# Input sums at the FFN's entry shared between VectorE and GpSimd, and a new order of the operand splits in each FFN block

## The edit

At the entry the low parts and sums of tiles 5 and 7 go to VectorE; GpSimd keeps tile 6. GpSimd makes the late part of XS4 ahead of a weight sum, and the high part of XS2's late columns is made ahead of XS3's early ones. In every block: the low part of P2's left operand is made after the sums and the square that the sample product reads; the difference q21 comes before the sample's addition; the first addition of P2 comes after the low part of P6's left operand; ScalarE makes P6's left operand ahead of its right one; GpSimd makes the low part of P2's right operand ahead of a weight sum.

```diff
 phase_f2_gps
-            for q in (5, 6, 7):
-                c = pair(q)
+            c = pair(6)
...
+        def sums(dve, q):
+            c = pair(q)
+            dve.wait_ge(f_high, high_made(q))
+            dve.tensor_tensor(XL[:, 4:8, 1, c], x22[:, :, c], XHf[:, 4:8, 1, c], ALU.subtract).then_inc(norm_split, 1)
+            dve.wait_ge(f_taken, NTILE + through(q))
+            dve.wait_ge(norm_split, low_made((q, "low")))
+            dve.tensor_tensor(XS3[:, :, c], x22[:, :, c], x12[:, :, c], ALU.subtract).then_inc(norm_split, 1)
+            dve.wait_ge(norm_split, low_made((q, "T3")))
+            dve.tensor_tensor(XS1[:, :, c], x12[:, :, c], x11[:, :, c], ALU.subtract).then_inc(norm_split, 1)
+            dve.wait_ge(norm_split, low_made((q, "T1")))
+            dve.tensor_tensor(XS2[:, :, c], XS3[:, :, c], x11[:, :, c], ALU.add).then_inc(norm_split, 1)
+
+        def last_sum(dve, q):
+            c = pair(q)
+            dve.wait_ge(norm_split, low_made((q, "T2")))
+            dve.tensor_tensor(XS4[:, :, c], x21[:, :, c], XS2[:, :, c], ALU.subtract).then_inc(norm_split, 1)
 phase_f2_dve
             x_taken(dve, 5)
+            sums(dve, 5)
+            last_sum(dve, 5)
             residual_added(dve, 7)
...
             x_taken(dve, 7)
+            sums(dve, 7)
             residual_added(dve, 8)
+            last_sum(dve, 7)
 phase_g_act
                     kept(b, P1, 1)
+                    x_high_part(act, 8)
                     kept(b, P1, 2)
-                    x_high_part(act, 8)
                     kept(b, P1, 3)
-                    sum_high("t3 early", t3h, XS3, EARLY)
                     up_high_part(act, b, P6)
                     sum_high("t2 late", t2h, XS2, LATE)
+                    sum_high("t3 early", t3h, XS3, EARLY)
                     sum_high("t3 late", t3h, XS3, LATE)
...
-                for k in (P6, P7, P4, P5, P3):
+                left_high_part(b, P6)
+                right_high_part(b, P6)
+                for k in (P7, P4, P5, P3):
 phase_g_gps
                 pool.tensor_tensor(sa, a22, a11, ALU.subtract).then_inc(pool_sums, 1)
+                if not b:
+                    pool.wait_ge(norm_split, low_made("T2"))
+                    pool.tensor_tensor(XS4[:, :, LATE], x21[:, :, LATE], XS2[:, :, LATE], ALU.subtract).then_inc(f_split, 1)
...
                 pool.tensor_tensor(a12, a12, sa, ALU.subtract).then_inc(pool_sums, 1)
                 if not b:
                     sum_low("t3 early", t3l, XS3, t3h, EARLY)
-                    pool.wait_ge(norm_split, low_made("T2"))
-                    pool.tensor_tensor(XS4[:, :, LATE], x21[:, :, LATE], XS2[:, :, LATE], ALU.subtract).then_inc(f_split, 1)
...
                 right_low_part(b, P1)
+                right_low_part(b, P2)
                 pool.wait_ge(d_psum, ND * b + 1)
...
-                right_low_part(b, P2)
                 right_low_part(b, P6)
 phase_g_dve
-                left_low_part(b, P2)
                 summed(b, P3, 0)
                 summed(b, P3, 1)
                 hidden_squared(b, "u12 early")
+                left_low_part(b, P2)
                 summed(b, P3, 2)
                 summed(b, P3, 3)
                 hidden_squared(b, "u12 late")
+                dve.wait_ge(u_squared, squared_count(b, "u12 late"))
+                dve.tensor_tensor(q21, q11, q21, ALU.subtract).then_inc(u_added, 1)
                 dve.wait_ge(d_psum, ND * b + 1)
                 dve.tensor_tensor(x1s, x1s, PS[:, 7, 0:256], ALU.add).then_inc(d_taken, 1)
-                dve.wait_ge(u_squared, squared_count(b, "u12 late"))
-                dve.tensor_tensor(q21, q11, q21, ALU.subtract).then_inc(u_added, 1)
...
                 for p in range(4):
                     added(b, P1, p)
-                added(b, P2, 0)
                 left_low_part(b, P6)
-                for p in range(1, 4):
+                for p in range(4):
                     added(b, P2, p)
```

More of the change, by code:

```diff
@@ L2239, in program @@
         EARLY, LATE = slice(0, 3 * P + 16), slice(3 * P + 16, TH)
-        HIGHS = [(q, kk) for q in range(4) for kk in range(2)] + [4, 5, 6, 7, "t2 early", 8, "t3 early", "t2 late", "t3 late",
+        HIGHS = [(q, kk) for q in range(4) for kk in range(2)] + [4, 5, 6, 7, "t2 early", 8, "t2 late", "t3 early", "t3 late",
                                                                  "t4", "t1"]
-        LOWS = [(q, kk) for q in range(4) for kk in range(2)] + [4, "t2 early", 8, "T3", "T1", "T2", "t2 late", "t1"]
-        POOLED = [(q, what) for q in (5, 6, 7) for what in ("low", "T3", "T1", "T2", "T4")] + [
-            "t3 early", "T4", "t3 late", "t4 early", "t4 late"]
+        LOWS = [(q, kk) for q in range(4) for kk in range(2)] + [4] + [(q, what) for q in (5, 7) for what in ("low", "T3", "T1", "T2", "T4")] + [
+            "t2 early", 8, "T3", "T1", "T2", "t2 late", "t1"]
+        POOLED = [(6, what) for what in ("low", "T3", "T1", "T2", "T4")] + ["T4", "t3 early", "t3 late", "t4 early", "t4 late"]
         def high_made(what):
@@ L2379, in phase_f2_gps @@
         def phase_f2_gps(pool):
-            for q in (5, 6, 7):
-                c = pair(q)
[L2382 to L2391, removed]
+            c = pair(6)
+            pool.wait_ge(f_high, high_made(6))
+            pool.tensor_tensor(XL[:, 4:8, 1, c], x22[:, :, c], XHf[:, 4:8, 1, c], ALU.subtract).then_inc(f_split, 1)
+            pool.wait_ge(f_taken, NTILE + through(6))
+            pool.tensor_tensor(XS3[:, :, c], x22[:, :, c], x12[:, :, c], ALU.subtract).then_inc(f_split, 1)
+            pool.wait_ge(norm_split, low_made((2, 1)))
+            pool.tensor_tensor(XS1[:, :, c], x12[:, :, c], x11[:, :, c], ALU.subtract).then_inc(f_split, 1)
+            pool.wait_ge(f_split, pooled((6, "T3")))
+            pool.tensor_tensor(XS2[:, :, c], XS3[:, :, c], x11[:, :, c], ALU.add).then_inc(f_split, 1)
+            pool.wait_ge(f_split, pooled((6, "T2")))
+            pool.tensor_tensor(XS4[:, :, c], x21[:, :, c], XS2[:, :, c], ALU.subtract).then_inc(f_split, 1)
         def residual_added(dve, q):
@@ L2543, in program @@
         HIGH_ORDER = [("up", P1), ("up", P2), ("up", P6), ("up", P7), ("up", P4), ("up", P5), ("left", P1), ("up", P3), ("right", P1),
-                      ("left", P2), ("right", P2)] + [(side, k) for k in (P6, P7, P4, P5, P3) for side in ("right", "left")]
+                      ("left", P2), ("right", P2), ("left", P6), ("right", P6)] + [
+                          (side, k) for k in (P7, P4, P5, P3) for side in ("right", "left")]
         KEPT, KEPT_AS = (P1, P6, P7), {P1: u11, P6: u12, P7: u22}
@@ L2800, in sum_high @@
             def sum_high(what, high, part, c):
[L2801 to L2805, removed]
+                if what == "t2 early":
+                    act.wait_ge(norm_split, low_made((7, "T2")))
+                else:
                     act.wait_ge(norm_split, low_made("T2"))
+                act.wait_ge(f_split, pooled({"t4": "T4", "t1": "t3 late"}.get(what, (6, "T2"))))
                 act.activation(high[:, :, c], part[:, :, c], ACT.Copy).then_inc(f_high, 1)
@@ L2811, in phase_g_act @@
                 last = b == NBLK - 1
-                up_high_part(act, b, P2)
                 if not b:
+                    up_high_part(act, b, P2)
                     squared(act, 8)
@@ L2977, in phase_g_dve @@
                 last = b == NBLK - 1
-                up_low_part(dve, b, P2)
                 if not b:
+                    up_low_part(dve, b, P2)
                     mean_square(dve, 8)
@@ L2982, in phase_g_dve @@
                     dve.wait_ge(f_high, high_made("t2 early"))
-                    dve.wait_ge(f_split, pooled((7, "T4")))
+                    dve.wait_ge(f_split, pooled((6, "T4")))
+                    dve.wait_ge(norm_split, low_made((7, "T4")))
                     dve.tensor_tensor(t2l[:, :, EARLY], XS2[:, :, EARLY], t2h.bitcast(F32)[:, :, EARLY], ALU.subtract).then_inc(norm_split, 1)
@@ L2986, in phase_g_dve @@
                     x_low_part(dve, 8)
+                    dve.wait_ge(f_taken, NTILE + through(8))
                     dve.wait_ge(norm_split, low_made(8))
                     dve.tensor_tensor(XS3[:, :, LATE], x22[:, :, LATE], x12[:, :, LATE], ALU.subtract).then_inc(norm_split, 1)
+                    dve.wait_ge(norm_split, low_made("T3"))
                     dve.tensor_tensor(XS1[:, :, LATE], x12[:, :, LATE], x11[:, :, LATE], ALU.subtract).then_inc(norm_split, 1)
```

## The program it belongs to

```python
x = x + mix @ w_out                          # 1024 wide
u = rmsnorm(x, g_ffn) @ w_up                 # 4096 wide
x = x + jnp.square(jax.nn.relu(u)) @ w_down
```

## Baseline

| what | value |
|---|---|
| time, median of 3 runs | 1500.14 us (1499.92 to 1503.34) |
| time of the profiled execution | 1504.5 us |
| its span in the profile | 1502.7 us |
| TensorE (PE) busy | 1412.1 us, 94% |
| VectorE (DVE) busy | 1020.5 us, 68% |
| GpSimd (POOL) busy | 602.2 us, 40% |
| ScalarE (ACT) busy | 532.2 us, 35% |
| chain that ended last | PE 78%, DVE 11%, issue 6%, ACT 3%, POOL 1% |

### Profiler output for the unedited kernel

How to read it: one execution, slowest core, us unless ns; L and a number is a source line. 1 busy time by engine, 2 the same in 40 slices (tenths; PEclk the granted TensorE clock), 3 DMA queues, 4 the chain that set the end, 5 groups by cost and what they waited for, 6 DMA issues and landing times.

```text
span 1502.7 us, 28686 instructions
## 1 busy us (share of the span) xinstructions
PE 1412.1 (94%) x11826; PEld 1242.5 (83%) x11826; DVE 1020.5 (68%) x1759; ACT 532.2 (35%) x917; POOL 602.2 (40%) x454
## 2 busy tenths in 40 slices
PE   6999999999999889898997999999999999999996
PEld 4989989999998566685777979797988989797984
DVE  6883655568852677664527895958687685958588
ACT  6342322322221567543313333332323333332324
POOL 2121221888710000002218572827456372827453
PEclk9999999999999999999999999999999999999998
DMA  7412103722206732297000322131303122131312
GB/s 210 169 42 61 29 15 62 111 67 75 63 8 216 278 120 71 101 384 258 29 3 29 114 67 104 56 114 41 108 23 128 43 87 84 56 115 43 114 32 116
DMA packets 109811, 144.59 MB, mean 96 GB/s; under 512 B 26738, under 2 KB 78774, under 8 KB 107762
## 3 DMA queue, kind: packets, MB, share of 16 engines
q1 hardware_dynamic: 107618, 138.04, 29.3%
q0 software_dynamic: 2064, 4.72, 0.8%
HBM read 126.31 MB, written 21.14 MB: 98 GB/s over the span
## 4 chain that ended last, share of the span: by engine, by line
PE 78%; DVE 11%; issue 6%; ACT 3%; POOL 1%; DMA 1%; SPq 0%; DVEq 0%; ACTq 0%; POOLq 0%
PE PS L343 7%; PE PS L344 7%; PE PS L345 7%; PE PS L2706 6%; PE PS L2708 6%; PE PS L2707 6%; PE PS L2745 5%; PE PS L2746 5%; PE PS L2747 5%; PE PS L1647 2%; PE PS L1668 2%; PE PS L1687 2%; PE PS L2199 2%; PE PS L2201 2%; PE PS L2200 2%
## 5 line engine op out<-in xcount | busy, mean ns | idle before, releaser
L2745 PE MATMUL PS<-R_wb,R_ua 128*128 128x512 f32 x448 | 178.0, 397 | 10.9 <-DVE R_ua L2951 8.8
L2973 DVE TENSOR_TENSOR R_x<-R_x,PS 128x512 f32<-128x512 f32 x256 | 161.5, 677 | 20.1 <-PE PS L2747 20.1
L2746 PE MATMUL PS<-R_wb,R_ua 128*128 128x512 f32 x448 | 174.7, 390 | 0.0
L2747 PE MATMUL PS<-R_wb,R_ua 128*128 128x512 f32 x448 | 174.6, 390 | 0.0
L2874 POOL TENSOR_TENSOR R_wb<-R_slot,R_wb 128x1024 fp32r<-128x1024 f32 x56 | 146.0, 2607 | 42.0 <-ACT R_wb L2782 42.0
L2623 DVE TENSOR_TENSOR R_wb<-R_slot,R_wb 128x1024 fp32r<-128x1024 f32 x56 | 83.2, 1486 | 98.0 <-ACT R_wb L2617 98.0
L604 POOL TENSOR_TENSOR R_w<-R_wstage,R_w 128x1024 fp32r<-128x1024 f32 x29 | 75.0, 2589 | 176.2 <-ACT R_w L599 176.2
L2782 ACT ACTIVATE R_wb<-R_slot 128x1024 fp32r<-128x1024 f32 x56 | 59.4, 1060 | 240.1 <-PE PS L2747 131.7
L343 PE MATMUL PS<-xn_high,R_w 128*128 128x352 f32 x384 | 125.9, 328 | 3.2 <-ACT R_hscr L733 2.0
L343 PE MATMUL PS<-R_w,xn_low 128*128 128x256 f32 x432 | 125.6, 291 | 0.0
L344 PE MATMUL PS<-xn_low,R_w 128*128 128x352 f32 x384 | 123.2, 321 | 2.2 <-issue 2.2
(11 more groups left out here) (441 smaller groups left out, 3848.3 us busy)
## 6 DMA issues: line engine op xcount, KB each, us to landing
R_slot<-in_w_up SPq DMA_DIRECT2D x32, 512.0 KB, 3.9
R_slot<-in_w_down SPq DMA_DIRECT2D x32, 512.0 KB, 3.3
R_t<-x_sums SPq DMA_DIRECT2D x7, 2112.0 KB, 7.7
R_wstage<-in_w_in SPq DMA_DIRECT2D x28, 512.0 KB, 4.2
R_cache<-in_cache_attn_v SPq DMA_DIRECT2D x56, 256.0 KB, 8.9
R_cache<-in_cache_attn_k SPq DMA_DIRECT2D x28, 256.0 KB, 5.8
R_cache<-in_cache_attn_k SPq DMA_DIRECT2D x7, 1024.0 KB, 9.7
bias_by_distance_copies<-bias_by_distance POOLq DMA_DIRECT2D x1, 4608.0 KB, 27.2
```

What stands on the lines that cost most here:

```text
L2745: pe.matmul(out, ul[:, f, ts], wh[:, f, :], start=(f == 0 and k in OPENS), stop=False, skip_group_check=True)
L2746: pe.matmul(out, uh[:, f, ts], wl[:, f, :], start=False, stop=False, skip_group_check=True)
L2747: mm = pe.matmul(out, uh[:, f, ts], wh[:, f, :], start=False, stop=(f == 1), skip_group_check=True)
L2973: ins = dve.tensor_tensor(part, part, PS[:, product_bank(k, p), :], ALU.add)
```

## A guess before measuring

TensorE was taken to set the end, so gains were its waits for VectorE: 1500.1 less 11 us in the blocks and 5 us at the entry gives 1484 us, range 1476 to 1495.

## On the chip

New time over old: 1.009, so slower.

The changed kernel takes 1515.47 us (median of 4 runs, 1513.44 to 1517.27) against 1500.72 us of the kernel before in the same runs: ratio 1.009, 95% interval 1.0076 to 1.0103. It is slower by 14.75 us. Its profiled span is 1515.5 us.

The account below looks back on a forecast made before the run.

Parts of the forecast that it names:

- three waits of TensorE for VectorE: From FFN entry on: 6.1 us before the sample product, 8.8 us before down-half products, 7.0 us once at the entry.
- the 7.0 us wait at the entry: TensorE's single wait for VectorE at the FFN's entry, of which the prediction counted 5 us as gain.
- its way to the other side: Slower case, about 1506 us: entry additions hold last tile 10 us, P1's last unit 1 us a block, P6's right operand late.
- GpSimd's low part for P2 comes earlier and so leaves s2 alone.: In each block, GpSimd's earlier low part was to spare s2, the 3.29 us source of P6's left operand.
- P2's left low part moved behind the early square: In each block, the 3.01 us low part no longer holds the sample product; most of 0.76 us a block goes.
- q21 and P6's left low part earlier: Shortens P6's 1.1 us a block left-operand wait; with the sample product's wait, 11 of 14.9 us gained.
- The entry, 5 us: At FFN entry, VectorE's sums near 0.7 us once GpSimd waits, against ten added additions: 5 of 7.0 us gained.
- the forecast of 2 to 3: At the entry, five VectorE additions of some 0.7 us before the last tile's normalisation may hold TensorE some 2 to 3 us.

## Review

### Why the prediction was wrong

The main cause: in each of the eight blocks GpSimd's work on the right operands of the down products, with ScalarE's high parts between its operations, is a serial chain with almost no slack, and the change delays it by 1.6 us, 13 us in all: it starts 0.67 us later, since ScalarE now makes P6's left high part first, and its weight sum w12 takes 1.0 us longer, since it has to wait for P6's left low part on VectorE. With the changed blocks alone the kernel takes 1515.5 us against 1503.2 us, which is the whole loss but for the noise (ratio 1.0086, 1.009 for the whole change); with the changed entry alone 1504.9 us, no difference beyond the noise.

- **The waits of TensorE taken as the price.** The prediction found three waits of TensorE for VectorE, 21.9 us together, and counted 16 us of them as gain. They did shrink or go where they were named: the sample product no longer waits, and the 7.0 us wait at the entry is gone. But TensorE then waited elsewhere, 24 times in place of 8 for a left operand, 25.3 us in place of 8.8. The failed step is that a wait was priced without asking what the next operand hangs on. From the end of P1's products on, P6's right operand, the weight sum w12, P7's right operand, made from w12, the weight sum w21 and P4's right operand, made from w21, pass through ScalarE and GpSimd one after the other, five GpSimd operations of 2.4 us, longer where VectorE is in the way. Counted from a fixed mark in the block, the start of VectorE's low part of the up weights of P3, P4's right high part starts 31.3 us behind it in the kernel before and 32.9 us behind it in the changed one, and eight times this difference is 13.0 us.

- **ScalarE's order, not priced at all.** P6's left operand is the sum s2, which VectorE makes from the difference q21. Making P6's left high part first means that the right one waits for s2. The prediction named a late right operand only among the parts of its way to the other side, 1506 us, and gave it no price of its own. In the kernel before, that order alone costs 27 us (1530.6 against 1503.7 us): the right high part starts 2.3 us later and the sum w12 takes 1.0 us longer, 3.3 us in each block. In the changed kernel the right part put first again brings the time down to 1505.2 us.

- **"GpSimd's low part for P2 comes earlier and so leaves s2 alone."** It met q21, the step ahead of s2: q21 takes 3.30 us beside it and 1.23 us with GpSimd's order put back. Nor was s2 left alone: it took 3.08 us, now beside the weight sum w11, against 3.29 us before. With only GpSimd's order put back the changed kernel takes 1505.0 us. With VectorE's moves in place, GpSimd's and ScalarE's orders cost time only together: 1505.2 and 1505.0 us with one of them, 1504.7 us with neither, 1515.5 us with both. For ScalarE to wait, s2 has to be late, and GpSimd's order made it late; in the kernel before it was late without that. I had expected GpSimd's order to be harmless, and the run showed otherwise.

- **P2's left low part moved behind the early square: right.** That VectorE operation no longer holds the sample product. It was to give most of 0.76 us a block, some 6 us; alone it made the kernel faster by 8 us (1495.5 against 1503.7 us, 4.5 to 9.2 by the interval), and a block shorter by 0.78 us.

- **q21 and P6's left low part earlier: wrong.** They were to shorten P6's wait for its left operand. With all three moves of VectorE in the kernel before it takes 1504.7 us, so these two give back the 8 us: P6's left low part starts while GpSimd is busy with the right one, the sum w12 right behind has to wait for it, and takes 3.39 in place of 2.40 us.

- **The entry, 5 us: mis-sized, it is 0.** The 7.0 us wait went, as forecast. But the additions ahead of the last tile's norm, with a weight split behind them that took 3.4 us beside GpSimd, held TensorE for 4.0 us, more than the forecast of 2 to 3. The rest was lost later: P4 of the first block waits 2.7 us for a low part of GpSimd's that ends at 836.6 us, against 836.9 us before, and behind this wait the granted clock was 0.50, its lower level, for 3.3 us, where it was 1.00 before. The prediction had neither. A run in which the last tile was normalised sooner (1495.9 us) was no faster than one with the entry of before (1495.2 us).

A slower clock doesn't explain the loss in the blocks: in the second and the third block the granted clock was 1.00 in both kernels. TensorE's busy time grew by 9.2 us, but 3.0 us of this lie ahead of 680 us, where the two kernels are the same. With the changed blocks alone, which are as slow, it grew by 2.9 us, and the two waits of the blocks (for left operands and before the sample product) grew from 14.9 to 25.6 us. What stays open is whether P4's low part at the entry would go faster on another engine: this was not tried.

### What to carry to other kernels

Before a wait is counted as a gain, follow the operand that the next product needs through every engine that makes it, and find the chain that has no slack; here the wait named VectorE, and the limit was a chain of GpSimd's, an engine busy for 40% of the span. Work moved earlier on one engine has to be laid beside the other engine's work of the same moment: the same move gave 8 us alone and nothing together with two others. What helped was the one harmless move of VectorE (P2's left low part behind the early square) with the weight sum w12 taken out of the chain into GpSimd's gap and P2's right low part made ahead of the sample product's end: 1492.0 us, faster than both kernels.

### What the runs showed of the hardware

In these traces, operations of VectorE and of GpSimd that each read two operands from the on-chip buffer (SBUF) exclude each other for their whole length. Four rows of the second block of the changed kernel show it, GpSimd's low part of P2, q21, GpSimd's weight sum w11 and s2:

```profile
942.80 2.41 POOL L2897 TENSOR_TENSOR R_wb<-R_slot,R_wb 128x1024 fp32r<-128x1024 f32 x1 [2.96 <-ACT R_wb L2803]
942.99 3.30 DVE L3052 TENSOR_TENSOR R_u<-R_u 128x1024 f32<-128x1024 f32 x1
945.17 3.37 POOL L2937 TENSOR_TENSOR R_slot<-R_slot 128x1024 f32<-128x1024 f32 x1
...
946.55 3.08 DVE L3056 TENSOR_TENSOR R_s<-R_u 128x1024 f32<-128x1024 f32 x1
```

GpSimd's low part runs from 942.80 to 945.21 us; q21 starts on VectorE at 942.99 us and ends at 946.29 us, 1.08 us behind it, which is about its time alone (1.23 us). GpSimd's next sum starts at 945.17 us in its row and ends at 948.54 us, 2.25 us behind q21, where 2.40 us is its time alone. s2 ends 1.1 us behind that sum. The blocked time stands in the operation's own duration, not in its idle time, so a VectorE row of 3.3 us where 1.2 us is usual is a row that waited. VectorE's additions that take one operand from the matmul accumulators (PSUM) kept their 0.6 to 0.7 us beside a busy GpSimd: five of them took 3.07 us from 955.20 us on, while GpSimd was at w12 until 957.54 us. The Trainium skill, "SBUF — State Buffer", section "SBUF: two separate sides", states this as an exclusive lock that whoever starts first holds for the whole instruction; the numbers above agree.
